# Choice weight and gate applied to expert results at the eviction instead of at the combination

**Trace summary.** How to read it: one execution, slowest core, us unless ns; L and a number is a source line. 1 busy time by engine, 2 the same in 40 slices (tenths; PEclk the granted TensorE clock), 3 DMA queues, 4 the chain that set the end, 5 groups by cost and what they waited for, 6 DMA issues and landing times.

```text
span 1102.9 us, 17260 instructions
## 1 busy us (share of the span) xinstructions
PE 921.6 (84%) x6701; PEld 510.2 (46%) x6702; DVE 221.1 (20%) x509; ACT 246.4 (22%) x451; POOL 171.1 (16%) x288
## 2 busy tenths in 40 slices
PE   3699999997999965998899997399939999887850
PEld 0345546753446443554455553374425555443420
DVE  1100355201545350000010010601420100000005
ACT  1111123221224131222222221420312222211112
POOL 2001002201001032211121211210211122111112
PEclk9999999999999986999999998699959999999995
DMA  9976464556242975999999983971482999999954
GB/s 380 307 297 230 154 223 163 191 208 248 103 147 94 380 270 199 393 418 418 417 424 421 417 341 142 406 318 62 174 326 87 416 376 420 416 424 422 420 217 170
DMA packets 69227, 320.90 MB, mean 291 GB/s; under 512 B 13252, under 2 KB 15588, under 8 KB 53952
## 3 DMA queue, kind: packets, MB, share of 16 engines
q1 hardware_dynamic: 54592, 290.75, 65.9%
q0 software_dynamic: 9856, 18.51, 4.8%
q10 hardware_dynamic: 4736, 11.01, 2.6%
HBM read 308.70 MB, written 20.53 MB: 299 GB/s over the span
## 4 chain that ended last, share of the span: by engine, by line
PE 36%; DMA 23%; DVE 3%; ACT 3%; issue 2%; SPq 2%; ACTq 0%; POOLq 0%; POOL 0%; DVEq 0%
PE ps L852 13%; PE ps L859 9%; PE ps L749 7%; DMA ring<-in_moe_w_down 7%; DMA deep<-in_moe_w_down 6%; DMA deep<-hrow,gi 3%; DMA ring<-in_moe_w_up 3%; DMA hrow<-deep 2%; SPq L379 2%; DMA yrows<-deep,si 2%; PE ps L828 1%; PE ps L788 1%; PE ps L770 1%; ACT deep L943 1%; DMA deep<-yrows 1%
## 5 line engine op out<-in xcount | busy, mean ns | idle before, releaser
L852 PE MATMUL ps<-ring,deep 128*64 128x256 f32 x1600 | 184.1, 388 | 14.1 <-DMA ring<-in_moe_w_up 10.3
L852 PEld LDWEIGHTS ps<-ring,deep 128*64 128x64 f32 x1600 | 120.1, 140 | 84.7 <-issue 16.7
L571 PE MATMUL ps<-deep,ring 128*128 128x384 f32 x384 | 129.0, 494 | 4.2 <-ACT deep L943 4.2
L1414 DVE TENSOR_TENSOR deep<-deep,ps 128x128 f32<-128x128 f32 x76 | 18.4, 284 | 452.8 <-PE ps L852 452.8
L859 PE MATMUL ps<-ring,deep 128*64 128x512 f32 x400 | 94.7, 617 | 8.3 <-DVE deep L1418 8.3
L571 PEld LDWEIGHTS ps<-deep,ring 128*128 128x128 f32 x384 | 72.6, 192 | 58.9 <-issue 10.5
L852 PE MATMUL ps<-deep 128*64 128x256 f32 x832 | 92.8, 380 | 5.3 <-DMA deep<-in_moe_w_up 4.4
L574 PE MATMUL ps<-ring,deep 128*128 128x512 f32 x192 | 87.9, 610 | 0.0
L749 PE MATMUL ps<-ring,deep 128*128 128x512 f32 x192 | 83.8, 594 | 1.4 <-ACT deep L1023 0.8
L852 PEld LDWEIGHTS ps<-deep 128*64 128x64 f32 x832 | 61.0, 137 | 40.8 <-issue 6.3
L504 PE MATMUL ps<-ring,scond 128*32 128x512 f32 x384 | 52.9, 674 | 21.2 <-DMA ring<-in_w_mod 20.4
(11 more groups left out here) (162 smaller groups left out, 776.9 us busy)
## 6 DMA issues: line engine op xcount, KB each, us to landing
ring<-in_w_mod SPq DMA_DIRECT2D x24, 2048.0 KB, 12.0
ring<-in_moe_w_gate SPq DMA_DIRECT2D x22, 2048.0 KB, 22.9
ring<-in_moe_w_up SPq DMA_DIRECT2D x22, 2048.0 KB, 27.6
ring<-in_moe_w_down SPq DMA_DIRECT2D x22, 2048.0 KB, 32.7
ring<-in_hgrn_w_in SPq DMA_DIRECT2D x10, 2048.0 KB, 8.6
deep<-in_moe_w_gate SPq DMA_DIRECT2D x10, 2048.0 KB, 20.9
deep<-in_moe_w_up SPq DMA_DIRECT2D x10, 2048.0 KB, 25.2
deep<-in_moe_w_down SPq DMA_DIRECT2D x10, 2048.0 KB, 30.8
```

What stands on the lines that cost most here:

```text
L571: last = mm(bank[:, 0:T], W[:, k, b * P:(b + 1) * P], hT[:, k, :], start=(k == 0), stop=(k == KD - 1))
L852: last = mm(ps[g * SLOTS:(g + 1) * SLOTS, GU_BANK[j], 0:2 * P], xt[:, b, h * SLOTS:(h + 1) * SLOTS], slot3(S[j])[:, k, g * F // 2:(g + 1) ...
```

**Timings so far.**

| what | value |
|---|---|
| profiled execution, its span | 1104.64 us, 1102.9 us |
| busy: TensorE, weight load, VectorE, ScalarE, GpSimd | 921.6, 510.2, 221.1, 246.4, 171.1 us |
| stretch 860 to 1050 us: DMA share, rate | 1.00, 413 GB/s |
| stretch 1075 to 1103 us: TensorE, VectorE busy | 0.0, 14.8 us |
| eviction of the expert result, L1102, ScalarE | 38 times, 597 ns each |
| three matrices of an expert, from issue to landing | 20.9 to 32.7 us |
| layer 0: first rows back, `x` complete | 689.85, 702.42 us |
| layer 1: first rows back, `x` complete | 1078.92, 1091.50 us |

**Task.**

```python
pg = softmax(t @ w_rg + b_rg); gi = argmax(pg); pgv = max(pg)
sel = (t @ w_re + b_re)[group gi]            # 4 experts of the chosen group
tv, ti = top_k(softmax(sel), 2); tv = tv / sum(tv)
gates = sum(one_hot(eidx, 16) * (pgv * tv))
hid = silu(t @ w_gate[e]) * (t @ w_up[e])
y = sum over e of gates[t, e] * (hid @ w_down[e])
x = x + g2[:, None, :] * y                   # g2: one gate vector for each request group
```

**Modification.** The weight of a token's choice is spread over slots by two further products of one-hot matrices, one for each request group, giving `slot_w` (slot x group x pass). The gate vector of the layer is loaded as halves (`gate_half`) that match the partitions of the expert result. In each pass VectorE forms `mix`, the gate of group 0 times the slot's weight for that group plus the same for group 1, and evicts the expert result multiplied by `mix`. `combine` adds the two rows and adds the sum to `x`. The computation of `wgt` moves ahead of that of the slot indices.

```diff
 router, TensorE, after the product for the indices
+                pe.wait_ge(m["slot_vals"], 1)
+                for g, tiles in enumerate([(0,), (1, 2)]):
+                    pairs = [(c, t) for t in tiles for c in range(2)]
+                    for n, (c, t) in enumerate(pairs):
+                        last = mm(ps[:, W_BANK, g * NE * WIN:(g + 1) * NE * WIN], pos_oh[:, c, t, :],
+                                  [sg, hid][c][:, t * NE * WIN:(t + 1) * NE * WIN],
+                                  start=(n == 0), stop=(n == len(pairs) - 1))
+                last.then_inc(m["slot_mm"], 1)
 expert loop, ScalarE
-                        act.wait_ge(m["y_mm"], k_)
-                        act.wait_ge(m["scattered"], 16 * k_ + 32)
-                        A(ysb, ps[:, Y_BANK, :], ACT.Copy).then_inc(m["y"], 1)
 combination, ScalarE
-                    A(yall[:, t, 1, :], yall[:, t, 1, :], ACT.Copy, scale=wgt[:, 1, t:t + 1]
-                      ).then_inc(M[l]["second"], 1)
 router, VectorE
-                dve.wait_ge(m["idx_mm"], 1)
-                V.tensor_scalar(slots_idx[:, 0:NE * WIN], ps[:, 3, 0:NE * WIN], -1.0, c_("base"), ALU.mult, ALU.add
-                                ).then_inc(m["idx_ready"], 1)
-
                 dve.wait_ge(m["exp_out"], 2)
...
                 dve.wait_ge(m["weights"], 1)
+                step(V.tensor_tensor(wv[:].rearrange("p c t w -> p (c t) w"), wnd[:],
+                                     wgt[:].rearrange("p c t -> p (c t)").unsqueeze(2).to_broadcast((P, ct, WIN)), ALU.mult))
+                dve.wait_ge(m["idx_mm"], 1)
+                V.tensor_scalar(slots_idx[:, 0:NE * WIN], ps[:, 3, 0:NE * WIN], -1.0, c_("base"), ALU.mult, ALU.add
+                                ).then_inc(m["idx_ready"], 1)
+
+                for c in range(2):
+                    ins = V.tensor_tensor([sg, hid][c][:, 0:TT * NE * WIN].rearrange("p (t e w) -> p t e w", t=TT, e=NE),
+                                          oh[:, c].unsqueeze(3).to_broadcast((P, TT, NE, WIN)),
+                                          wv[:, c].rearrange("p t (o w) -> p t o w", o=1).to_broadcast((P, TT, NE, WIN)), ALU.mult)
+                ins.then_inc(m["slot_vals"], 1)
 expert loop, VectorE
+                dve.wait_ge(m["slot_mm"], 1)
+                V.tensor_copy(slot_w[:].rearrange("p g n -> p (g n)"), ps[:, W_BANK, 0:2 * NE * WIN]).then_inc(m["slot_w"], 1)
...
                             V.tensor_copy(hidT[:, j, :], ps[:, HID_BANK[j], 0:P]).then_inc(m["hidT"], 1)
+                        V.tensor_copy(w_now[:], slot_w[:, :, bass.ds(e * WIN + w, 1)].rearrange("p g o -> p (g o)")
+                                      ).then_inc(m["w_now"], 1)
+                        dve.wait_ge(m["w_now"], k_)
+                        V.tensor_scalar(mix[:], gate_half[:, 0, :], w_now[:, 0:1], None, ALU.mult).then_inc(m["mix"], 1)
+                        dve.wait_ge(m["mix"], first)
+                        V.scalar_tensor_tensor(out=mix[:], in0=gate_half[:, 1, :], scalar=w_now[:, 1:2], in1=mix[:],
+                                               op0=ALU.mult, op1=ALU.add).then_inc(m["mix"], 1)
+                        dve.wait_ge(m["mix"], second)
                         dve.wait_ge(m["y_mm"], k_)
+                        dve.wait_ge(m["scattered"], 16 * k_ + 32)
+                        V.tensor_tensor(ysb, ps[:, Y_BANK, :], mix[:], ALU.mult).then_inc(m["y"], 1)
 
                     dve.sem_inc(m["used"], 1)
 combination, VectorE
-                    dve.wait_ge(m["second"], t + 1)
                     a, b = yall[:, t, 0, :], yall[:, t, 1, :]
-                    step(V.scalar_tensor_tensor(out=a, in0=a, scalar=wgt[:, 0, t:t + 1], in1=b,
-                                                op0=ALU.mult, op1=ALU.add))
-                    step(V.tensor_tensor(a, a, gate_bc[:, 1, GROUP_OF[t], :], ALU.mult))
+                    step(V.tensor_tensor(a, a, b, ALU.add))
                     V.tensor_tensor(x[:, t, :], x[:, t, :], a, ALU.add).then_inc(m["x_done"], 1)
 gates of the layer, GpSimd: four loads of 64 partitions x 512 in place of two of 128 x 1024
+            def mod_gate_halves(l, signal):
+                for g in range(2):
+                    for h in range(2):
+                        q = 5 * D + h * C512
+                        pool.dma_start(gate_half[h * SLOTS:(h + 1) * SLOTS, g, :],
+                                       scratch["mod"][l][g:g + 1, q:q + C512].to_broadcast((SLOTS, C512))
+                                       ).then_inc(signal, 16)
```

More of the change, by code:

```diff
@@ L79, in program @@
         x = sb("x", [P, TT, D])
-        gate_bc = sb("gate_bc", [P, 2, 2, D])
+        gate_bc = sb("gate_bc", [P, 1, 2, D])
+        gate_half = sb("gate_half", [P, 2, C512])
+        mix = sb("mix", [P, C512])
+        slot_w = sb("slot_w", [P, 2, NE * WIN])
+        w_now = sb("w_now", [P, 2])
         WORK = 15800
@@ L262, in program @@
                 "hrow_out", "zeroed", "si_set", "gi_set", "gathered", "turned", "xt", "gate_up_mm",
-                "silu", "hid", "hid_turned", "hidT", "y_mm", "y", "scattered", "used", "all_out", "second", "weights", "x_done",
+                "silu", "hid", "hid_turned", "hidT", "y_mm", "y", "scattered", "used", "all_out", "weights", "x_done", "slot_vals", "slot_mm", "slot_w", "w_now", "mix",
                 "exp_in", "exp_out"]})
@@ L345, in chunk_of @@
             return (c // 4, c % 4) if c < 12 else (3 + (c - 12) // 3, (c - 12) % 3)
-        XT_BANK, GU_BANK, HID_BANK, Y_BANK = 0, [1, 2], [3, 4], 5
+        XT_BANK, GU_BANK, HID_BANK, Y_BANK, W_BANK = 0, [1, 2], [3, 4], 5, 6
         def modulated_parts(name, l, which, engine):
@@ L1126, in _ @@
             experts(0)
-            combine(0)
             squares("a1")
@@ L1142, in _ @@
             experts(1)
-            combine(1)
             squares("fin")
@@ L1399, in experts @@
                 dve.reg_mov(half, 0)
+                dve.wait_ge(m["slot_mm"], 1)
+                V.tensor_copy(slot_w[:].rearrange("p g n -> p (g n)"), ps[:, W_BANK, 0:2 * NE * WIN]).then_inc(m["slot_w"], 1)
+                dve.wait_ge(m["slot_w"], 1)
                 with dve.Fori(0, NE) as e:
                     windows = dve.value_load(npass[0:1, bass.ds(e, 1)], min_val=1, max_val=WIN)
-                    with dve.Fori(0, windows):
+                    with dve.Fori(0, windows) as w:
                         dve.reg_add(n, n, 1)
@@ L1456, in _ @@
             hgrn()
-            dve.wait_ge(mod_in[1], 16 * 8)
+            dve.wait_ge(mod_in[1], 16 * 10)
             residual(0)
@@ L1473, in _ @@
             route(1)
+            dve.wait_ge(mod_in[3], 16 * 6)
             experts(1)
-            dve.wait_ge(mod_in[3], 16 * 4)
             combine(1)
@@ L1603, in mod_columns, with mod_gates @@
                         pool.dma_start(colmod[:, l, c, g, :], v).then_inc(signal, 16)
-            def mod_gates(l, w, signal):
+            def mod_gates(l, signal):
                 for g in range(2):
-                    q = 2 + 3 * w
-                    pool.dma_start(gate_bc[:, w, g, :], scratch["mod"][l][g:g + 1, q * D:(q + 1) * D]
-                                   .to_broadcast((P, D))).then_inc(signal, 16)
+                    pool.dma_start(gate_bc[:, 0, g, :], scratch["mod"][l][g:g + 1, 2 * D:3 * D].to_broadcast((P, D))
+                                   ).then_inc(signal, 16)
[5 more added lines that the diff above has]
+                                       scratch["mod"][l][g:g + 1, q:q + C512].to_broadcast((SLOTS, C512))
+                                       ).then_inc(signal, 16)
             G_.memset(scond[:], 0.0).then_inc(scond_zero, 1)
@@ L1621, in _ @@
                     mod_columns(0, 3, mod_in[1])
-                    mod_gates(0, 0, mod_in[1])
-                    mod_gates(0, 1, mod_in[1])
+                    mod_gates(0, mod_in[1])
+                    mod_gate_halves(0, mod_in[1])
                 for d in range(2):
@@ L1639, in _ @@
             pool.wait_ge(out_x[0], 6)
-            mod_gates(1, 0, mod_in[2])
+            mod_gates(1, mod_in[2])
             experts(0)
@@ L1646, in _ @@
             rms("m1")
-            mod_gates(1, 1, mod_in[3])
+            mod_gate_halves(1, mod_in[3])
             experts(1)
```

**Forecast.** The prediction took a serial tail after each expert layer as the bound. Per layer, 5.0 us gained less 0.4 and 0.1 gives 4.5; two layers give 9 us, so 1096.5 us, range 1094 to 1100.

**Outcome.** The kernel now needs 0.7% less time.

The changed kernel took 1098.83 us (median of ten runs, 1093.22 to 1100.76) against 1105.12 us before (median of ten): a ratio of 0.993, 95% interval 0.9912 to 0.9948, which is 7.7 us less, with 5.7 to 9.7 us in the interval. The ratio is taken over all runs and is close to that of the means; the two medians lie 6.3 us apart. Its profiled execution took 1099.1 us, with a span of 1097.3 us.

The account below looks back on a forecast made before the run.

Parts of the forecast that it names:

- A serial tail bounds the kernel where the change acts: After each expert layer: last result stored, read back in three 1 MB tiles, combined on VectorE, everything later waits; 12.5 us.
- Two additions a tile keep pace with rows that come back 2.5 us apart: Combination after each layer's experts: two additions of 1.24 us match the rows' return, ending at 1086.45, a gain of 5.0 us.
- 0.4 us a layer is given back: Tail after the combination: GpSimd's mean-square steps, about 2.8 us a tile beside VectorE, follow more closely, taking back 0.4 us.
- The last eviction loses 0.1 us a layer on VectorE: Final eviction of 512 columns moves from ScalarE (0.60 us) to VectorE with a product (0.69 us): 0.1 us lost.
- The weights computed ahead of the indices fit in some 3 us: Before the gather: added work should hide, since indices were set at 809.5 and the gather went out at 812.25.
- The mix of the gates hides under the down projection: Expert loop: mixing the gates takes about 1.5 us of VectorE a pass, under 3.65 us of down projection.
- The way to slower: Expert loop: weight buffers released 0.7 us later starve the stream, 22 us lost against 9 gained, 1119 us; slower's chance 0.04.

**Why the prediction came out as it did.**

The main cause of the outcome is the shorter combination behind each layer's experts: VectorE passes twice instead of three times over each 128x1024 tile, and ScalarE's pass ahead of it is gone. With the rest of the change kept and only these passes put back, the time returned to that of the kernel before (ratio 0.9997, interval 0.9983 to 1.0012). With only the passes taken away, in the second layer of the kernel before (weights and gate left out there), it fell by 6.1 us (3.8 to 8.3).

The forecast was 1096.5 us in a range of 1094 to 1100, a gain of 9 us; measured were a median of 1098.83 us and, over all runs, a gain of 7.7 us (5.7 to 9.7). Point by point:

- **A serial tail bounds the kernel where the change acts.** So it was. The tail was shortened by 9.1 us in the trace, and the time followed within its uncertainty, though VectorE's work over the whole kernel rose from 221.1 to 293.4 us.
- **Two additions a tile keep pace with rows that come back 2.5 us apart, and 5.0 us are gained a layer.** From the first operation to the complete `x`, the combination took 7.5 us in both layers instead of 12.5: 5.0 us. In layer 1 VectorE began on tiles 0, 1 and 2 at 1077.72, 1080.31 and 1082.77. The 1.24 us for one pass over 1,024 columns held too: the additions after took 1.224 to 1.226 us. The Trainium skill, page "VectorE: DVE Perf Modes", section on the TRN2 errata, gives (N + 151) / 0.96 ns for a float32 `tensor_tensor` addition, by an estimate 1,224 ns for 1,024 columns; the trace agrees.
- **0.4 us a layer is given back, since the mean squares on GpSimd follow more closely.** Mean squares and the norm after the complete `x` took 0.5 us more in layer 1 (3.2 to 3.8) and 0.4 us more in layer 0 (2.2 to 2.6). GpSimd was still at the second tile when the third tile's square was done.
- **The last eviction loses 0.1 us a layer on VectorE.** The product took 0.69 us instead of ScalarE's 0.60. From the last down product to the start of the scatter it was 1.73 us instead of 1.55: 0.2 lost, the term undersized by 0.1 us.
- **The weights computed ahead of the indices fit in some 3 us.** In layer 1 the indices were set at 807.6 us and the gather of the tokens' rows went out at 810.8, released by the copy of the rows as before.
- **The mix of the gates hides under the down projection.** It took 1.4 us a pass, and the eviction still waited 2.5 us a pass for TensorE.
- **The way to slower, a starved weight stream by later release, at 1119 us.** It did not happen. The stream ran at 414 GB/s after and 413 before, and with the old length of the combination put back the rest of the change moved the time by -0.3 us (-1.9 to 1.3). From the first gate product of a layer to its last down product it was 250.0 and 247.3 us after, 249.3 and 247.1 before.

What stays open is the gap of 1.4 us between the tails (9.1) and the timed gain (7.7); by the medians, 6.3 us apart, it is 2.8 us. It is within the uncertainty of the timing, and no run shows a cause for it: with one of the two passes put back, trace and time agreed within 0.4 us. Where nothing was changed, two traces differ by more than this: from the first tail to the second the kernel before took 374.4 us, and 371.9 us with only the combination behind that stretch shortened.

How the gain divides: ScalarE's pass put back alone lengthened the two tails by 3.65 us, the third VectorE pass by 6.2 us, both by 8.55 us. The shares don't add up, since with three passes VectorE covers part of ScalarE's latency.

**What to carry to other kernels.**

When a kernel waits for one last result, move the per-row arithmetic to a place where an engine waits anyhow: here 1.4 us of work in each of 38 passes cost nothing that could be measured, and the two passes a tile that it replaced at the end of the two layers had cost 9 us of the path. Check in the same trace how fast the data come back, since that is the next limit: with rows 2.5 us apart, one more pass of VectorE removed should bring no more than the pass behind the last rows, some 1.2 us a layer (an estimate from the trace, not run). The path after the change ends in GpSimd's mean squares, whose two steps took 1.23 and 1.59 us for the second tile, so these come next. Where an engine executes in order, look at what a helper pass stands in front of: ScalarE's copy of the last tile held back the square of the first.

**What the runs showed of the hardware.**

Small GpSimd copies became slower where VectorE reads two tensors from SBUF. The timeline of the changed kernel, in two passes of layer 1:

```profile
832.28 0.75 DVE L1433 SCALAR_TENSOR_TENSOR mix<-gate_half,w_now,mix 128x512 f32<-128x512 f32 x1
832.43 0.64 POOL L1535 COPY gi<-slots_idx 128x1 uint32 x1 [6.92 <-issue]
...
844.14 0.75 DVE L1433 SCALAR_TENSOR_TENSOR mix<-gate_half,w_now,mix 128x512 f32<-128x512 f32 x1
844.28 0.66 POOL L1535 COPY gi<-slots_idx 128x1 uint32 x1 [6.28 <-issue]
```

The page of the kernel before, the group of the same copies:

```profile
L1519 POOL COPY gi<-slots_idx 128x1 uint32 (+1 forms) x40 | 7.3, 183 | 281.4 <-issue 209.3
```

In the changed kernel the copy of one column began inside VectorE's operation and ended 0.04 to 0.05 us after it, both times: 0.64 to 0.66 us instead of the 0.18 us of a copy that ran alone. Over all 40 copies the mean went from 183 to 400 ns. The same happened in the tail of layer 1: the mean-square step of the second tile (L1582, at 1084.07) began 0.04 us into an addition of VectorE, took 1.23 us and ended 0.05 us after it, where the median of this step is 0.19 us. The Trainium skill, page "SBUF — State Buffer", section "Who interferes with whom", says that a VectorE instruction with two inputs in SBUF contends with a GpSimd instruction that reads SBUF; the trace agrees, since the copy ends with VectorE's operation. In the loop it cost nothing that could be measured: with the old length of the combination put back, slow copies and all, the kernel took 0.3 us less than before (interval from 1.9 less to 1.3 more). In the tail such steps lie on the path, and they did so before the change as well (1.23 us at 1089.06). After it, the second tile's steps took 1.23 and 1.59 us and held GpSimd to 1086.98 us, while ScalarE was done with the third tile's square at 1086.44 us: this wait is the 0.5 us given back in layer 1.
